# Another order for the opening steps of a Mamba-2 SSD group in a hybrid decoder layer

**Trace summary.** How to read it: one execution, slowest core, us unless ns; L and a number is a source line. 1 busy time by engine, 2 the same in 40 slices (tenths; PEclk the granted TensorE clock), 3 DMA queues, 4 the chain that set the end, 5 groups by cost and what they waited for, 6 DMA issues and landing times.

```text
span 3103.6 us, 55103 instructions; the slowest of 8 cores (3081.7 to 3103.6 us)
## 1 busy us (share of the span) xinstructions
PE 2586.5 (83%) x14797; PEld 1354.2 (44%) x15072; DVE 1967.0 (63%) x3842; ACT 1621.1 (52%) x3396; POOL 1349.6 (43%) x2618
## 2 busy tenths in 40 slices
PE   1677778768887999999999778776888889999999
PEld 1334444435554444444444344443555534444444
DVE  0236666666774569877751666665766645987784
ACT  2336677656655345544421677775565633544441
POOL 4223343236645566655211322223554455755511
PEclk9799999889999999999999998988998999999999
DMA  8546768332313455444442000003222153644342
GB/s 152 112 57 94 107 104 110 67 48 35 42 28 92 146 174 180 163 156 146 141 123 48 15 15 8 8 1 55 35 39 31 29 182 111 234 132 140 133 143 82
DMA packets 86571, 288.54 MB, mean 93 GB/s; under 512 B 10168, under 2 KB 18488, under 8 KB 83776
## 3 DMA queue, kind: packets, MB, share of 16 engines
q0 software_dynamic: 55872, 175.73, 26.9%
q1 hardware_dynamic: 30400, 109.27, 10.7%
HBM read 319.09 MB, written 55.07 MB: 121 GB/s over the span
## 4 chain that ended last, share of the span: by engine, by line
PE 50%; ACT 15%; DVE 14%; issue 13%; DMA 4%; POOL 3%; ACTq 1%; DVEq 1%; SPq 0%; POOLq 0%; another core or an unknown queue 0%
PE ps L115 47%; DVE xT L136 3%; DVE ag L136 2%; PE ps L118 2%; ACT junk L121 2%; ACT PT L121 2%; ACT lnv L121 2%; DMA rowd<-x 2%; DVE av L136 1%; ACT rs L121 1%; DVE rowb L124 1%; ACT xT L121 1%; DVE bcf L136 1%; DMA rowd<-bgate 1%; DVE qf L140 1%
## 5 line engine op out<-in xcount | busy, mean ns | idle before, releaser
L115 PE MATMUL ps<-hT,wup 128*128 128x512 bf16 x2757 | 620.1, 380 | 19.0 <-DVE ag L136 14.9
L115 PEld LDWEIGHTS ps<-hT,wup 128*128 128x128 bf16 x2816 | 273.5, 98 | 356.8 <-issue 37.8
L121 ACT ACTIVATE PT<-ps 128x512 bf16<-128x512 f32 (+3 forms) x640 | 307.1, 525 | 158.4 <-PE ps L115 133.7
L115 PE MATMUL ps<-wdn,actT 128*128 128x512 bf16 x1379 | 310.2, 379 | 2.0 <-DVE actT L124 0.4
L124 POOL TENSOR_TENSOR sq<-qf 128x512 bf16<-128x512 f32 x128 | 145.8, 1139 | 355.5 <-DVE qf L140 355.0
L136 DVE SCALAR_TENSOR_TENSOR ag<-ps,pfm_sb,ag 128x511 f32<-128x511 f32 x352 | 263.4, 748 | 40.7 <-ACT ag L121 7.2
L136 DVE SCALAR_TENSOR_TENSOR av<-ps,pfm_sb,av 128x511 f32<-128x511 f32 x352 | 263.3, 748 | 33.1 <-DVE av L124 0.9
L124 POOL TENSOR_TENSOR rowa<-rowa,rowb 128x512 f32<-128x512 f32 x128 | 162.3, 1268 | 236.9 <-DVE rowb L124 235.0
L115 PE MATMUL ps<-hT,wqk 128*128 128x512 bf16 x985 | 253.2, 400 | 8.1 <-ACT lnv L121 2.7
L121 ACT ACTIVATE ag<-ag 128x512 f32<-128x512 f32 x176 | 110.9, 630 | 255.6 <-DVE ag L136 255.6
L115 PE MATMUL ps<-qT,kT 128*128 128x512 bf16 (+3 forms) x600 | 193.2, 360 | 55.9 <-ACT PT L121 21.7
(11 more groups left out here) (189 smaller groups left out, 5088.0 us busy)
## 6 DMA issues: line engine op xcount, KB each, us to landing
wup<-w_up_bf POOLq DMA_DIRECT2D x176, 512.0 KB, 4.3
wx<-w_xbc POOLq DMA_DIRECT2D x96, 256.0 KB, 3.9
rowd<-x SPq DMA_DIRECT2D x32, 512.0 KB, 3.7
rowa<-x SPq DMA_DIRECT2D x32, 512.0 KB, 3.6
x_scr<-rowa SPq DMA_DIRECT2D x32, 512.0 KB, 2.6
rowa<-x_scr SPq DMA_DIRECT2D x32, 512.0 KB, 4.9
y<-rowa SPq DMA_DIRECT2D x32, 512.0 KB, 2.7
w_up_bf<-w_up POOLq DMA_DIRECT2D x22, 512.0 KB, 17.8
```

Source lines behind the costliest of these rows:

```text
L115: return NO_INST if self.h is None else self.h.matmul(out, lhsT=lhsT, rhs=rhs, start=start, stop=stop)
L121: return NO_INST if self.h is None else self.h.activation(out=out, in_=in_, func=func, **kw)
```

**Timings so far.**

| | before |
|---|---|
| three timed runs, us | 3105.73, 3371.59, 3407.24 |
| the profiled execution, us | 3105.13 |
| its span, us | 3103.6 |
| PE busy in the span | 2586.5 us (83%) |
| DVE busy | 1967.0 us (63%) |
| ACT busy | 1621.1 us (52%) |
| POOL busy | 1349.6 us (43%) |

**Task.**

```python
# D_MODEL 1024, BATCH 16, SEQ 2048, 16 SSM heads of 64, 2 groups, state 128, conv width 4
def hybrid_token_mixer(h, w_in, ...):
    proj = h @ w_in
    q, k, v, z, xbc, dt = jnp.split(proj, [o1, o2, o3, o4, o5], axis=-1)
    ...                                        # MoBA attention -> y_attn
    xbc = jax.nn.silu(causal_dwconv(xbc, conv_ssm_w, conv_ssm_b))
    xs, bm, cm = jnp.split(xbc, [D_SSM, D_SSM + SSM_GROUPS * SSM_STATE], axis=-1)
    dt = jax.nn.softplus((dt + dt_bias).astype(jnp.float32))
    a = -jnp.exp(a_log.astype(jnp.float32))
    y = ssd_chunked(xs * dt[..., None], dt * a, bm, cm)   # decays from cumsum(dt * a)
    y = y + xs * d_skip[:, None]
    y = y.reshape(bsz, seq, D_SSM) * jax.nn.silu(z)
    y_ssm = rms_norm(y by group, ssm_norm_g)
    return jnp.concatenate([y_attn, y_ssm], axis=-1) @ w_out
# then x = x + gate1 * mixer, and a ConvFFN sub-layer
```

**Change tried.** Only the order of the steps ahead of the chunk loop changes; every engine's instructions, tiles and buffers stay what they are. Before, B and C are finished and every x tile's `pj` is directly followed by the same tile's `sil`. After, x tile 0 is projected ahead of `cum`, tiles 1 and 2 around `acs`, and each x tile's `sil` stands behind a later tile's `pj`; the four `dec` steps stand in two pairs, and `cb` 1 stands near the end.

```diff
     yield ("dt",)
     for cc in (8, 9, 10):
         yield ("pj", 0, cc)
+    yield ("sil", 0, 8)
+    yield ("pj", 0, 11)
+    yield ("pj", 0, 0)
     yield ("cum",)
-    for cc in (8, 9):
+    for cc in (9, 10, 11):
         yield ("sil", 0, cc)
-    yield ("pj", 0, 11)
-    for cc in (10, 11):
-        yield ("sil", 0, cc)
+    yield ("pj", 0, 1)
     yield ("acs", 0)
+    yield ("pj", 0, 2)
     yield ("btr", 0)
+    yield ("sil", 0, 0)
+    yield ("sil", 0, 1)
+    yield ("pj", 0, 3)
     yield ("cb", 0)
+    yield ("sil", 0, 2)
+    yield ("pj", 0, 4)
+    yield ("dec", 0, 0)
+    yield ("dec", 0, 1)
+    yield ("sil", 0, 3)
+    yield ("pj", 0, 5)
+    yield ("dec", 0, 2)
+    yield ("dec", 0, 3)
+    yield ("sil", 0, 4)
+    yield ("pj", 0, 6)
+    yield ("sil", 0, 5)
+    yield ("pj", 0, 7)
     yield ("cb", 1)
-    for k in range(4, 12):
-        yield ("pj", 0, TILES[k])
-        if k >= 8:
-            yield ("dec", 0, k - 8)
-        yield ("sil", 0, TILES[k])
+    yield ("sil", 0, 6)
+    yield ("sil", 0, 7)
     for gi in range(2):
         yield ("z", 0, gi)
```

**Forecast.** The prediction took the ACT-DVE loop in the run-ups as the bound, not PE. About 12.5 us saved in each of two run-ups, 25 us off 3105.7, gave 3080 us, range 3066 to 3097.

**Outcome.** New time over old: 0.9908, so faster.

The changed kernel took 0.9908 of the time before, 95% interval [0.9894, 0.9922]: about 28.6 us of 3106. Its timed executions were 3077.13, 3077.44, 3082.22 and 3382.95 us, those of the kernel before 3105.73, 3107.45, 3371.59 and 3407.24.

What follows compares the result with a forecast made beforehand.

Steps and rivals of the forecast that it cites:

- The step that failed: Chunk loop behind the run-ups: claimed unchanged, so it adds nothing to the forecast and takes nothing back.
- The gain per run-up: DVE's 19.3 us of waits for ACT's tap in a run-up: about 12.5 us go, in both run-ups 25 us.
- The limit: Run-up: the ACT-DVE loop bounds it before, at 64.5 and 64.2 us for 35.5 us of DVE work; DVE after.
- What was to stay: DVE idle in a run-up: about 3 us at the cumulative sums, 1.5 and 2.7 at the decay pairs, some 7 us.
- The way to the other side: Both run-ups: late B transpose or weight tiles stall in-order PE as long as the old waits; 3110 us, no separate chance.
- That nothing takes it back: Chunk loop behind the run-ups: itself unchanged, so the whole 25 us saved ahead of it stays saved.

**Why the forecast time held, and the step that failed.**

The main cause is the loop between ACT and DVE on the x tiles of the run-up (the opening steps ahead of the chunk loop), opened by moving each Silu behind a later tile's tap pass (ACT's pass over a projected tile, which DVE's three passes need). Before, ACT's in-order queue held tile k's Silu, which needs DVE's last tap, ahead of tile k+1's tap pass; the two engines took turns, and a tile cost 4.0 us, or 5.3 with a decay, for 2.45 us of DVE work, as DVE's timeline before shows:

```profile
655.84 2.45 DVE L136 SCALAR_TENSOR_TENSOR xT<-ps,pfm_sb,xT 128x511 f32<-128x511 f32 x3 [1.55 <-ACT xT L121]
659.85 2.45 DVE L136 SCALAR_TENSOR_TENSOR xT<-ps,pfm_sb,xT 128x511 f32<-128x511 f32 x3 [1.55 <-ACT xT L121]
665.13 2.45 DVE L136 SCALAR_TENSOR_TENSOR xT<-ps,pfm_sb,xT 128x511 f32<-128x511 f32 x3 [2.83 <-ACT xT L121]
```

With the Silu one tile later and nothing else changed, the two run-ups of a core shrank from 129.4 to 110.5 us together, and the kernel took 0.994 of its time. With the four decays (Exps, which need another ACT table than the Silus) in pairs as well, they took 105.6 us and the kernel 0.9906, against 105.4 us and 0.9908 for the whole change.

- **The step that failed.** The prediction said that the chunk loop is unchanged and put it at nothing. Its instructions were unchanged, but its first `y` and state matmuls took 8.0 us per core in all instead of 11.4, 3.3 us less before rounding, since PE ran more of them at the full granted clock of 1.00. With the run-ups' 24.0 that makes 27.3 us, against the 25 forecast and 28.6 by the ratio (24.2 to 32.9 by its interval). The times don't show this term apart: with the later Silu and the pairs alone these matmuls took 10.7 us, and the kernel was as fast.
- **The gain per run-up, a little too large.** The prediction took 19.3 us of DVE's waits for ACT's tap pass, let 3, 1.5 and 2.7 us of them stay, and forecast 12.5 us; its own terms give 12.1. Measured 12.1 and 11.8 us, as means of the eight cores. On the two profiled cores the first run-up lost 11.3 us, 10.7 of them these waits. The time was put at 3080 from 3105.7; three executions took 3077.13, 3077.44 and 3082.22 us. It came out because the gain per run-up was right to within 0.7 us and the missing 3.3 us are small beside the range of 3066 to 3097.
- **The limit.** The prediction named that loop as the bound, and DVE as the limit once it is open. The loop was right. DVE became the limit at the tiles without a decay: in the run-up profiled after, three x tiles follow each other on it without a gap (9 passes in 7.17 us). At the two pairs of decays ACT is the limit, with 5.37 and 5.07 us from tap pass to tap pass for 2.45 us of DVE work.
- **What was to stay.** About 7 us of DVE's waits for the tap pass: 3 us behind the cumulative sums and 1.5 and 2.7 at the pairs of decays. Measured 3.28, 2.20 and 2.62, so the first pair was put too low by 0.7. Another 0.5 us stands at the first B tile, where two of the eight cores before waited as well; in all 19.3 us became 8.6.
- **The way to the other side.** The feared stall of PE, a late transpose of B and late weight tiles behind the time-step chain, would have ended at 3110 us. ACT did hold B's and C's Silus behind the chain, and DVE paid 3.28 us there. PE's waits for those Silus, 4.5 and 3.2 us before, were gone, and no new wait for weight tiles took their place.
- **That nothing takes it back.** This is not settled. In the profiled executions the mean span of the cores fell by 21.0 us, less than the 27.3 above, and the time between the two stretches that were measured was 4.9 us longer after (1420.7 against 1415.8). One execution of each kernel does not tell whether that is the change.
- **What the prediction left undivided.** It priced the new order as a whole and did not say that its most visible part, x tiles between the steps of the time-step chain, adds next to nothing to the rest as far as the runs show. Alone, that part took 7.7 us off the two run-ups (ratio 0.9965). The whole change took off 0.1 more than the later Silu and the pairs do without it. DVE's waits of 2.76 us at tile 11 and 2.15 at x tile 0, which it fills, come back as 3.28 us at x tile 1 and longer waits at the decays (4.82 us against 3.05). The whole change also has the second pair one tile earlier and `cb` 1 (the second product of C and B) near the end, and what these cost or bring was not tried alone.
- **The pairs.** Alone they took 2.7 us off the two run-ups, because DVE still waited for each Silu and the tap pass behind it. With the Silu later and single decays, ACT has no idle time at those tiles (4.59 us from tap pass to tap pass with two loads of 1.28 us in it), and pairing took off 4.9 (110.5 to 105.6). The Trainium skill, in "ScalarE: Activation LUTs", section "What ACT_TABLE_LOAD costs", gives 1283 ns for a load and a drain of about 1380 ns on top. The trace with the Silu later alone agrees on the load, 1.28 us, and shows no drain: a load starts 0.79 us after the start of a tap pass that takes 0.77 us, and the Exp behind the load starts 1.30 us after the load does (661.86 - 660.56).

**What to carry to other kernels.**

Where two in-order engines pass a tile to and fro, look for a step in one queue that waits for the other engine and stands ahead of the step that feeds it the next tile; moving it one tile later needed no further buffer here and was worth more than the pairing or the interleave by itself. Only then count table loads: grouping the Exps took 4.9 us off two run-ups once ACT had become the limit at those tiles, and 2.7 before. Judge a reorder by its parts, since an interleave that fills one wait can open another, here 3.28 us for 2.76 and 2.15.

**What the runs showed of the hardware.**

PE's granted clock in the first `y` matmuls differed between kernels and even between the two run-ups of one core, with the same instructions. In the variant with the Silu later and the decays in pairs, on core 0, the windows are

```profile
core 0: us, PE busy (x) PEld busy (x) DVE busy (x) ACT busy (x) POOL busy (x), PEclk, DMA share, GB/s
662.00:671.77 9.77, 5.31 (x26) 2.50 (x25) 7.75 (x12) 7.23 (x12) 3.80 (x14) 1.00 0.45 70
671.77:675.22 3.45, 3.45 (x34) 2.99 (x35) 2.83 (x5) 0.00 (x0) 0.84 (x1) 1.00 0.00 0
2142.32:2152.09 9.77, 5.30 (x26) 2.50 (x25) 7.74 (x12) 7.23 (x12) 3.79 (x14) 0.97 0.44 65
2152.09:2158.29 6.20, 6.20 (x34) 5.34 (x35) 2.93 (x6) 0.00 (x0) 1.27 (x1) 0.50 0.01 3
```

At 1.00, which is 2.4 GHz, the stretch takes 3.45 us; at 0.50, which is 1.2 GHz, 6.20. In the 9.77 us ahead of either stretch PE did the same: 26 matmuls, busy for 5.31 and 5.30 us. So up to 2.75 us of a stage hang on the clock that PE is granted in it, which a sum of unchanged instructions doesn't contain, and what PE did just ahead does not tell the two apart. Why they fell on different sides stays open.
